# The final products of fifteen finished rows on GpSimd instead of VectorE

## What was changed

For rows 0 to 14 the product leaves VectorE's program. GpSimd makes it in two instructions once it has finished its earlier work: by final_g as soon as the sum of squares has read the tile, then by the scale. Stores of these rows wait for GpSimd's count p_y. Rows 15 to 19 stay on VectorE, and the counts for their stores are renumbered.

```diff
@@ side_plan
                 put("act", last + 2, "ysq", r)
                 put("act", last + 2, "yrs", r)
-                put("dve", last + 4, "yfin", r)
@@ build_program
+        p_y, p_yg = sem("p_y"), sem("p_yg")
@@ vector_program
             def yfin(r):
                 y = yres[r % 2]
                 dve.wait_ge(a_ry, r + 1)
-                if r == 0:
-                    dve.wait_ge(d_fg, 16)
                 dve.scalar_tensor_tensor(out=y[:, :], in0=y[:, :], scalar=rst[:, 140 + r:141 + r],
                                          in1=final_g_bc[:, :], op0=ALU.mult, op1=ALU.mult).then_inc(v_y, 1)
...
-                elif kind == "yfin":
-                    yfin(step[1])
@@ gpsimd_program
+            pool.wait_ge(d_fg, 16)
+            for r in range(15):
+                y = yres[r % 2]
+                pool.wait_ge(a_ysq, r + 1)
+                pool.tensor_tensor(out=y[:, :], in0=y[:, :], in1=final_g_bc[:, :], op=ALU.mult).then_inc(p_yg, 1)
+                pool.wait_ge(p_yg, r + 1)
+                pool.wait_ge(a_ry, r + 1)
+                pool.tensor_scalar_mul(out=y[:, :], in0=y[:, :], scalar1=rst[:, 140 + r:141 + r]).then_inc(p_y, 1)
@@ sync_program
-                sp.wait_ge(v_y, r + 1)
+                if r < 15:
+                    sp.wait_ge(p_y, r + 1)
+                else:
+                    sp.wait_ge(v_y, 1)
                 sp.dma_start(out=dst, in_=yres[r % 2][:, :]).then_inc(d_y[r % 2], 16)
             for j in range(3):
-                sp.wait_ge(v_y, 17 + j)
+                sp.wait_ge(v_y, 2 + j)
...
-                sp.wait_ge(v_y, 20 + n)
+                sp.wait_ge(v_y, 5 + n)
```

## What the kernel has to compute

```python
def _back(x, gate, a_out, attn, g_b, w_o):
    y = jnp.concatenate([a_out, attn * jax.nn.silu(g_b)], axis=-1) @ w_o
    return x + gate * y

def _rmsnorm(x, g):
    xf = x.astype(jnp.float32)
    y = xf * lax.rsqrt(jnp.mean(xf * xf, axis=-1, keepdims=True) + EPS)
    return (y * g.astype(jnp.float32)).astype(x.dtype)

y_prompt = _rmsnorm(xp, final_g)
y_sample = _rmsnorm(xs, final_g)
```

## Baseline

| what | value |
|---|---|
| time, median of 3 runs | 608.54 us (607.5 to 608.54) |
| profiled execution, its own time | 610.65 us |
| its span (core 6, the slowest of 600.8 to 609.0 us) | 609.0 us |
| PE busy | 527.4 us (87%) |
| VectorE busy | 403.6 us (66%) |
| ScalarE busy | 375.1 us (62%) |
| GpSimd busy | 72.6 us (12%) |
| chain that ended last | PE 68%, DVE 8%, issue 8%, ACT 7%, DMA 5%, POOL 2% |

### Profiler output for the unedited kernel

One profiled execution on the slowest core, in us unless ns is written; L12 is line 12 of the kernel. 1 busy time (PEld: TensorE's weight loads), 2 busy tenths in 40 slices (PEclk: granted clock), 3 DMA queues, 4 the chain that ended last, 5 costly groups with the idle time before them and its releaser, 6 DMA issues.

```text
span 609.0 us, 11869 instructions; the slowest of 8 cores (600.8 to 609.0 us)
## 1 busy us (share of the span) xinstructions
PE 527.4 (87%) x3754; PEld 256.5 (42%) x3754; DVE 403.6 (66%) x546; ACT 375.1 (62%) x591; POOL 72.6 (12%) x71
## 2 busy tenths in 40 slices
PE   0139977989999999999799989899898989999895
PEld 0133434534444545444344444344444444444442
DVE  2232394585475475455685889978779696977946
ACT  3114667865674674564555767568776776867654
POOL 1433410620240230330000000000000000000000
PEclk9999879989999999999899999899999999999998
DMA  7999973070130100009890224110312111040314
GB/s 228 335 309 282 343 183 139 2 164 1 19 113 26 19 0 1 2 1 137 139 242 2 70 75 169 70 70 14 114 50 102 38 71 70 33 146 32 139 70 173
DMA packets 20058, 63.90 MB, mean 105 GB/s; under 512 B 4512, under 2 KB 5408, under 8 KB 17952
## 3 DMA queue, kind: packets, MB, share of 16 engines
q1 hardware_dynamic: 15264, 57.11, 27.7%
q0 software_dynamic: 4736, 6.03, 7.2%
HBM read 58.29 MB, written 10.88 MB: 114 GB/s over the span
## 4 chain that ended last, share of the span: by engine, by line
PE 68%; DVE 8%; issue 8%; ACT 7%; DMA 5%; POOL 2%; SPq 0%; DVEq 0%; ACTq 0%; POOLq 0%
PE p_A L664 14%; PE p_M L664 9%; PE p_O L664 9%; PE p_A L475 9%; PE p_O L475 4%; DMA s_sgb<-w_ada 4%; ACT s_PT L1079 3%; PE p_A L484 2%; PE p_A L465 2%; DVE s_accD L1492 2%; POOL s_sga L1560 2%; PE p_O L766 2%; PE p_M L511 1%; ACT s_hT L939 1%; PE p_A L665 1%
## 5 line engine op out<-in xcount | busy, mean ns | idle before, releaser
L1079 ACT ACTIVATE s_PT<-p_A 128x1024 bf16<-128x1024 f32 x160 | 163.1, 1024 | 71.9 <-PE p_A L665 57.8
L1492 DVE TENSOR_TENSOR s_accD<-s_accD,s_PT 128x1024 f32<-128x1024 f32 x126 | 154.0, 1223 | 13.8 <-ACT s_PT L1079 5.9
L664 PE MATMUL p_A<-s_QpT,s_ckvT 64*128 64x512 bf16 x320 | 118.3, 382 | 7.1 <-ACT s_PT L1079 4.1
L665 PE MATMUL p_A<-s_QpT,s_ckvT 64*128 64x512 bf16 x320 | 118.8, 384 | 0.0
L664 PEld LDWEIGHTS p_A<-s_QpT,s_ckvT 64*128 64x128 bf16 x320 | 30.0, 94 | 64.6 <-issue 54.3
L664 PE MATMUL p_O<-s_PT,s_ckv_tok 64*128 64x512 bf16 x160 | 49.9, 389 | 0.2
L665 PE MATMUL p_O<-s_PT,s_ckv_tok 64*128 64x512 bf16 x160 | 50.0, 390 | 0.0
L1228 DVE TENSOR_REDUCE s_ss<-s_sga 128x4 f32<-128x512 f32 x20 | 13.6, 685 | 53.7 <-POOL s_sga L1560 53.7
L665 PE MATMUL p_A<-s_QrR,s_KrT 64*128 64x512 bf16 x128 | 48.6, 379 | 0.0
L664 PE MATMUL p_A<-s_QrR,s_KrT 64*128 64x512 bf16 x128 | 48.4, 378 | 0.0
L664 PE MATMUL p_M<-s_PT,s_ckv_tok 64*128 64x512 bf16 x156 | 46.7, 375 | 0.2
(11 more groups left out here) (343 smaller groups left out, 1204.8 us busy)
## 6 DMA issues: line engine op xcount, KB each, us to landing
s_xres<-xs SPq DMA_DIRECT2D x15, 512.0 KB, 3.3
ys<-s_yres SPq DMA_DIRECT2D x12, 512.0 KB, 2.8
s_xin<-xs SPq DMA_DIRECT2D x8, 512.0 KB, 6.4
s_wo_st<-w_o SPq DMA_DIRECT2D x8, 512.0 KB, 4.2
s_xin<-xp SPq DMA_DIRECT2D x4, 512.0 KB, 8.7
s_QpT<-w_ada SPq DMA_DIRECT2D x2, 1024.0 KB, 11.7
s_aout<-w_ada SPq DMA_DIRECT2D x2, 1024.0 KB, 15.8
s_sgb<-w_ada SPq DMA_DIRECT2D x2, 1024.0 KB, 20.8
```

The lines of the kernel that those rows point to most:

```text
L664: pe.matmul(out_lo, lhsT=lhs_lo, rhs=rhs_lo, start=start, stop=stop, skip_group_check=True)
L665: return pe.matmul(out_hi, lhsT=lhs_hi, rhs=rhs_hi, start=start, stop=stop, skip_group_check=True)
L1079: act.activation(out=PT[U % NPT][:, :], in_=psA[U % 2][:, :], func=AF.Exp).then_inc(a_exp, 1)
L1492: dve.tensor_tensor(out=ad[:, :], in0=ad[:, :], in1=PT[U % NPT][:, :], op=ALU.add).then_inc(v_acc, 1)
```

## Expected

TensorE was taken to bound the second phase, with VectorE the next limit. Of 33 to 48 us added on VectorE, some 6 us were to reach the end: 614 us, range 607 to 623.

## Timing with the edit

Run time went up by 3.4%.

The kernel took 628.99 us (median of 4 executions, 628.6 to 629.56) against 608.54 us (607.5 to 610.05) for the kernel before in the same comparison: ratio 1.0335, 95% interval 1.0312 to 1.0358. It is about 20 us slower. The profiled execution has its longest span on core 1, 627.0 us; in the kernel before it was core 6, 609.0 us.

A forecast was written before the change was run, and what follows sets the result against it.

The forecast's parts named there:

- the first link of the mechanism: On VectorE: GpSimd passes that read SBUF hold the accumulating adds, which have two inputs in SBUF; 3.5 to 4.5 us per row.
- a cast that met a product: Evidence used: a VectorE cast meeting a GpSimd product took 1.67 us for 1792 elements; 2048 took 1.29 us alone.
- The cost to VectorE: Per row, 3.5 to 4.5 us of blocking for 1.28 us saved, net 2.2 to 3.2 us; 33 to 48 us added.
- some 6 us: Part of the 33 to 48 us added on VectorE that was expected to reach the kernel's end.
- the prediction's own share: Share of VectorE's added time expected to reach the end: some 6 us of 33 to 48 us.
- filling VectorE evenly against its idle time: Second phase: some 5 to 8 us added per 45 us against 7 us idle, so VectorE fills up and TensorE waits.
- where three rows share a block: Second phase: the places where TensorE was expected to wait most, as adds, exponentials and row additions come late; no separate size.
- The gain side: If VectorE simply had its 19 us of products back, some lag would go, worth 2 to 5 us at the end.
- That TensorE never waits for a product directly: On VectorE: none of the fifteen products of 1.28 us waits long by itself, and TensorE never waits for one directly.
- Stores some 3 to 5 us later: Row stores leave some 3 to 5 us later, but two rows pass before the buffer is needed; the tail is unchanged.

## Looking back

### Why the prediction was wrong

The prediction was 614 us, 607 to 623, slower with a chance of 0.72. The direction came true, and so did the first link of the mechanism, the held adds; the way from there to the end was wrong, and the time lies outside the range. The main cause of the measured 20 us: GpSimd's two passes read SBUF and hold VectorE's accumulating adds (1472 ns in the mean instead of 1223). In six places this makes a row addition late that TensorE waits for, 2.1 to 4.6 us each time, and five of these waits came with a stretch at TensorE's 1.2 GHz level that the kernel before does not have. With the same passes added to the kernel before, on a tile nobody uses, the kernel took 639.68 us in its fastest execution, against 606.13; with GpSimd writing for a like time instead, 606.2 us; with the change's passes left out, 599.33 us.

- That VectorE's adds, with two inputs in SBUF, are held by a GpSimd pass that reads SBUF: right. It was an inference from a cast that met a product. The Trainium skill ("SBUF — State Buffer", Who interferes with whom) says that a VectorE instruction with two SBUF inputs contends with a GpSimd instruction that reads SBUF, and not with one that only writes it; the runs agree with both, with adds of 1472 and 1222 ns.
- The cost to VectorE, 3.5 to 4.5 us of blocking per row, net 33 to 48 us: too large. The adds grew by 31.4 us, 2.1 us per row, against 19.2 us given away: 12 us net. The passes were mis-sized as well. GpSimd's product by final_g was put at 2.5 us and took 2.91 us in the mean; its pass by the scale was put at 1 to 2 us and took 3.56 us in the mean, 2.84 us at the end of the attention, where the recorded adds had stopped. But the whole record of a pass does not hold: one add took 1.21 us, from 542.24 us on, inside a record of the pass by the scale from 540.33 to 543.89 us.
- What of that reaches the end, "some 6 us" of 33 to 48: this step failed most. About 20 us reached the end, out of only 12 net; at the prediction's own share the 12 us would have given some 2 us, so the hold put too large hid part of this error by luck. The estimate treated the hold as filling VectorE evenly against its idle time. VectorE did not fill up (35.66 us busy of 45). It was late at six moments that matter to TensorE, whose waits for row additions grew from 10.9 to 21.5 us. With the passes of four rows begun after the next row's addition, the adds were held just as long (184.6 us instead of 185.4) and the kernel took 615.33 us, against 606.13 for the kernel before beside it.
- TensorE's clock: no term in the sum. Five more stretches at granted clock 0.50 to 0.51 came with waits of 2.1 to 3.5 us and cost an estimated 8.9 us, nearly half of the loss. A stretch of 45 us of the kernel before had shown a clock of 1.00, and the sum took it as given.
- That TensorE would wait most where three rows share a block: not so. The two three-row blocks have one place each, where five units of the attention grew by 3.8 us; in the last two two-row blocks the growth is 4.5 and 3.5 us.
- The gain side, an estimated 2 to 5 us if VectorE simply had its time back: too small. Without the products of these rows at all, the kernel gained 6.8 us. That TensorE never waits for a product directly was true and misled: a product ahead of a row addition delays that addition, and TensorE waits for it.
- Stores some 3 to 5 us later, of no weight: right as far as the runs show. Passes on a tile that no store waits for cost some 34 us, more than the change.

### What to carry to other kernels

Before work moves from VectorE to GpSimd, ask what VectorE does meanwhile: in these runs its instructions with two inputs in SBUF were held by GpSimd passes that read SBUF (adds of 1472 ns instead of 1223), so an engine that looked free (12% busy here) takes back more than it gives. Judge a hold by the place where it falls, not by busy sums: look for the instruction behind it that the bounding engine waits for, and move the work past that instruction if it can't be avoided; here that still left the kernel 9 us slower than before. Add a term for the clock: here, waits of 2.1 to 3.5 us on TensorE came with stretches at half clock that cost an estimated 1.3 to 2.7 us each.

### What the runs showed that was not expected

- GpSimd's product by a per-partition scale (one tile input, 2.84 us at the end of the attention, with no add recorded beside it) is slower than its product of two tiles (2.42 us there), both 128x1024 f32.
- Zero fills of 952 ns each, 85.7 us in all, left VectorE's two-input adds at 1222 ns.
- An add that met GpSimd's two-input product took 3.38 us and ended 1.09 us after that product's record; another took its usual 1.21 us inside a record of the pass by the scale. A record of GpSimd is not the length of its hold.
- GpSimd seems to be held as well: in the change the records of the pass by the scale are 3.56 us or longer where one of these adds was still under way at their start, and 2.84 us in the three where none was.
